# Which event frees a slot of a two-slot weight ring, and where four modulation units stand in its order

**Trace summary.** The page is one execution under the profiler, slowest core; times in us unless marked ns, Lnnn a source line. Parts: engine busy times, 40 slices in busy tenths (PEclk is TensorE's granted clock), DMA queues, the critical chain, the costliest instruction groups (busy, mean ns, idle before and its releaser), DMA issues.

```text
span 1991.2 us, 28659 instructions
## 1 busy us (share of the span) xinstructions
PE 1801.4 (90%) x11642; PEld 1382.7 (69%) x11642; DVE 1222.2 (61%) x1605; ACT 489.6 (25%) x734; POOL 684.9 (34%) x383
## 2 busy tenths in 40 slices
PE   5999867898979999999889999989889996899998
PEld 4888536776747777777567787877667774566665
DVE  6959446653568888888630395738643544467664
ACT  3121324432021010100221211211143013344443
POOL 2765000001416666666335553005332663000000
PEclk9999658998879999999899999569899998899999
DMA  4222321121123222222312221002211234588884
GB/s 200 102 89 85 127 85 45 46 89 65 43 107 137 85 91 99 84 88 102 105 44 85 85 85 64 1 0 85 101 46 61 85 137 171 205 341 335 331 325 173
DMA packets 34067, 230.49 MB, mean 116 GB/s; under 512 B 4132, under 2 KB 4388, under 8 KB 8232
## 3 DMA queue, kind: packets, MB, share of 16 engines
q1 hardware_dynamic: 30240, 214.48, 29.7%
q10 hardware_dynamic: 2136, 10.24, 1.3%
q0 software_dynamic: 1584, 4.21, 0.6%
HBM read 220.98 MB, written 9.50 MB: 116 GB/s over the span
## 4 chain that ended last, share of the span: by engine, by line
PE 74%; DVE 13%; DMA 4%; ACT 4%; issue 3%; POOL 1%; SPq 0%; DVEq 0%; ACTq 0%; POOLq 0%
PE psum L386 72%; DVE arena L1505 4%; DVE arena L1511 4%; DMA arena<-units 2%; ACT arena L1147 2%; PE psum L390 1%; DVE arena L1508 1%; DMA normed<-units 1%; ACT L1147 1%; DVE tiny L1519 1%; DVE expert_lo L1505 1%; ACT expert_hi L1147 1%; DMA weight_ring<-units 1%; ACT tiny L1147 0%; DMA arena<-x 0%
## 5 line engine op out<-in xcount | busy, mean ns | idle before, releaser
L1147 ACT ACTIVATE arena<-psum 128x512 f32<-128x512 f32 (+4 forms) x295 | 148.9, 520 | 894.0 <-PE psum L386 781.2
L386 PE MATMUL psum<-arena 64*64 64x64 f32 (+5 forms) x2908 | 264.4, 284 | 40.6 <-DVE arena L1505 25.9
L386 PEld LDWEIGHTS psum<-arena 64*64 64x64 f32 (+3 forms) x2908 | 186.4, 168 | 101.0 <-issue 47.4
L386 PE MATMUL psum<-normed_hi,w_in_hi 128*128 128x512 f32 x512 | 203.9, 398 | 14.0 <-DVE in_lo L1505 8.0
L386 PE MATMUL psum<-normed_hi,w_in_lo 128*128 128x512 f32 x512 | 202.4, 395 | 0.0
L386 PE MATMUL psum<-in_lo,w_in_hi 128*128 128x512 f32 x512 | 202.0, 395 | 0.0
L1511 DVE SCALAR_TENSOR_TENSOR arena<-arena,fixed_data 128x512 f32<-128x512 f32 x134 | 190.5, 1422 | 13.5 <-DVE arena L1508 0.2
L1505 DVE TENSOR_TENSOR arena<-arena,psum 128x512 f32<-128x512 f32 (+2 forms) x200 | 110.7, 588 | 131.7 <-PE psum L386 83.2
L2321 POOL TENSOR_TENSOR w_ff_lo<-weight_ring,w_ff_hi 128x1024 fp32r<-128x1024 f32 x66 | 166.6, 2524 | 5.5
L2321 POOL TENSOR_TENSOR w_in_lo<-weight_ring,w_in_hi 128x1024 fp32r<-128x1024 f32 x64 | 163.5, 2555 | 5.3
L1505 DVE TENSOR_TENSOR arena<-arena 128x512 f32<-128x512 f32 (+3 forms) x200 | 143.2, 727 | 13.5 <-PE psum L386 5.6
(11 more groups left out here) (226 smaller groups left out, 3571.1 us busy)
## 6 DMA issues: line engine op xcount, KB each, us to landing
weight_ring<-units SPq DMA_DIRECT2D x124, 1024.0 KB, 4.9
arena<-units SPq DMA_DIRECT2D x55, 1024.0 KB, 7.5
normed<-units SPq DMA_DIRECT2D x20, 1024.0 KB, 8.4
slots<-arena ACTq DMA_DIRECT2D x7, 516.0 KB, 5.0
arena<-slots SPq DMA_DIRECT2D x7, 516.0 KB, 5.8
fixed_data<-fixed ACTq DMA_DIRECT2D x1, 2944.0 KB, 11.9
arena<-x SPq DMA_DIRECT2D x4, 512.0 KB, 5.9
arena<-bias_rows ACTq DMA_DIRECT2D x2, 896.0 KB, 5.6
```

What stands on the lines that cost most here:

```text
L386: return nc.tensor.matmul(o, l, r, start=start, stop=stop)
L1147: return nc.scalar.activation(o, i, func, **kw)
```

**Old kernel.**

| what | value |
|---|---|
| time, median of 3 runs | 1993.12 us (1986.49 to 1999.49) |
| time of the profiled execution | 1993.12 us |
| its span in the profile | 1991.2 us |
| TensorE matmul busy | 1801.4 us (90%) |
| VectorE busy | 1222.2 us (61%) |
| GpSimd busy | 684.9 us (34%) |
| ScalarE busy | 489.6 us (25%) |
| share of the chain of waits: TensorE, VectorE, DMA | 74%, 13%, 4% |
| ring loads | 124 of 1024 KB, 4.9 us median from issue to landing |
| mean granted TensorE clock | 0.922 of full speed |

**Task.**

```python
# first block
p  = rms_norm(x) @ w_in                      # SSD and RWKV-7 mixers on p
h  = x + rms_norm(mixers(p) @ w_out)
u  = causal_conv(rms_norm(h) @ ffn_w_up)     # gated, d_ff = 2816
h  = h + rms_norm((silu(u_gate) * u_value) @ ffn_w_down)
# second block
mod = silu(c) @ w_mod + b_mod                # 1024 x 6144: shifts, scales, gates
h1 = rms_norm(h) * (1 + sc1) + sh1
h  = h + gt1 * hybrid_mixer(h1 @ w_in2, ...)
h2 = rms_norm(h) * (1 + sc2) + sh2
h  = h + gt2 * hier_moe(h2)
```

**Patch.** A new semaphore, `weights_used`, counts units whose first use is done: the first matmul on a modulation unit, or the first chunk's high part of a split unit. The load of unit u waits until unit u - 1 has been so counted, in place of waiting until unit u - 2 is fully split or its row is copied out. The pairs of late modulation units move ahead of the first unit of the projection that follows them, and GpSimd waits for the second row of the pair before it splits that unit. The loads become six loops without special cases.

```diff
--- before.py
+++ after.py
@@ -28,7 +28,7 @@
 N_MOD = 6 * D // 256
 W_MOD_UNIT = 14
 N_MOD1 = 20
-W_MOD2_UNITS = (W_MOD_UNIT + N_MOD1 + 5, W_MOD_UNIT + N_MOD1 + 7 + 33)
+W_MOD2_UNITS = (W_MOD_UNIT + N_MOD1 + 4, W_MOD_UNIT + N_MOD1 + 4 + 2 + 33)
 CH = 64
 NC = T // CH
 EXP_HALF = 0.6065306597126334
@@ -462,6 +462,8 @@
                         k = 2 * j + r
                         last = mm(o[32 * j:32 * j + 32, 0:256], csil[:, k:k + 1].to_broadcast([P, 32]), w[:, k, :],
                                   r == 0, r == 1)
+                        if r == 0 and j == 0:
+                            last.then_inc(sem("weights_used"), 1)
                 close(last, "mod_rows", i)
 
             def last_modulation(g):
@@ -2303,6 +2305,10 @@
                 v = 16 * (u // RING + 1)
                 pool.wait_ge(sem(f"weights{u % RING}_loaded"), v if it is None else it * (16 * per // RING) + v)
 
+            def unit_begun(u, it=None, per=0):
+
+                pool.wait_ge(sem("weights_used"), u + 1 if it is None else it * per + (u + 1))
+
             def split_unit(weights, i, it=None):
 
                 u, q = unit[0] + i, chunk[0] + 2 * i
@@ -2317,16 +2323,20 @@
 
                         pool.sem_inc(sem("chunk_waited"), 1)
                     first = nc.gpsimd.tensor_scalar(hi, raw, 1.0, 1.0, ALU.mult, ALU.mult)
-                    ch.link(first)
+                    if c == 0:
+
+                        first.then_inc(sem("weights_used"), 1)
+                        unit_begun(u, it, 2)
+                    else:
+                        ch.link(first)
                     nc.gpsimd.tensor_tensor(lo, raw, hi.bitcast(F32), ALU.subtract).then_inc(sem("split_ready"), 1)
 
-            def split_units(weights, n, between=0):
+            def split_units(weights, n):
 
                 split_unit(weights, 0)
-                unit[0] += between
                 times = (n - 1) // 2
                 with pool.Fori(0, times) as it:
-                    ch.enter(it, 4)
+                    ch.enter(it, 2)
                     split_unit(weights, 1, it)
                     split_unit(weights, 2, it)
                 ch.leave(times)
@@ -2347,10 +2357,12 @@
             filled(pool, "ry_w", 3)
             split_units(w_out1, 4)
 
-            filled(pool, "mix", KT - 1)
-            split_units(w_ff, 3 * NF, 2)
-            filled(pool, "ffn_down", ("last", 0, KT - 1))
-            split_units(w_in2, 18, 2)
+            unit[0] += 2
+            filled(pool, "mod_rows", N_MOD1 + 1)
+            split_units(w_ff, 3 * NF)
+            unit[0] += 2
+            filled(pool, "mod_rows", N_MOD1 + 3)
+            split_units(w_in2, 18)
 
             pool.wait_ge(sem("gla_out_ready"), 4)
             split_units(w_br[0], 2 * 6)
@@ -2378,49 +2390,26 @@
                 sp.dma_start(A(XT + t * D, D), x[t * P:(t + 1) * P, :]).then_inc(sem("x_loaded"), 16)
             for u in range(RING):
                 sp.dma_start(ring[:, u, :], units[u, :, :]).then_inc(sem(f"weights{u}_loaded"), 16)
+            def stream(first, end, skip):
+
+                pairs = (end - first) // RING
+                with sp.Fori(0, pairs) as i:
+                    for j in range(RING):
+
+                        sp.wait_ge(sem("weights_used"), RING * i + (first + j - RING + 2))
+                        sp.dma_start(ring[:, (first + j) % RING, :],
+                                     units[bass.ds(RING * i + (first + j + skip), 1), :, :].rearrange("a p n -> (a p) n"))\
+                            .then_inc(sem(f"weights{(first + j) % RING}_loaded"), 16)
+                for u in range(first + RING * pairs, end):
+                    sp.wait_ge(sem("weights_used"), u - RING + 2)
+                    sp.dma_start(ring[:, u % RING, :], units[u + skip, :, :]).then_inc(sem(f"weights{u % RING}_loaded"), 16)
+
             end1 = W_MOD_UNIT + N_MOD1
-            mods = dict([(W_MOD_UNIT + i, i) for i in range(N_MOD1)] +
-                        [(W_MOD2_UNITS[g] + j, N_MOD1 + 2 * g + j) for g in range(2) for j in range(2)])
-
-            def place_of(u):
-
-                if u in mods:
-                    return W_MOD_UNIT + mods[u]
-                return u + sum(1 for m in range(N_MOD1, N_MOD) if W_MOD_UNIT <= u < W_MOD2_UNITS[(m - N_MOD1) // 2])
-
-            def halves_split(u):
-
-                return 2 * (u + 1 - sum(1 for m in mods if m <= u))
-
-            def load_unit(u):
-
-                before = u - RING
-                if before in mods:
-                    emptied(sp, "mod_rows", mods[before])
-                else:
-                    sp.wait_ge(sem("split_ready"), halves_split(before))
-                sp.dma_start(ring[:, u % RING, :], units[place_of(u), :, :]).then_inc(sem(f"weights{u % RING}_loaded"), 16)
-
-            def stream(first, end):
-
-                times = (end - first) // RING
-                with sp.Fori(0, times) as i:
-                    for j in range(RING):
-                        u = first + j
-                        sp.wait_ge(sem("split_ready"), i * (2 * RING) + halves_split(u - RING))
-                        sp.dma_start(ring[:, u % RING, :],
-                                     units[bass.ds(RING * i + place_of(u), 1), :, :].rearrange("a p n -> (a p) n"))\
-                            .then_inc(sem(f"weights{u % RING}_loaded"), 16)
-                for u in range(first + RING * times, end):
-                    load_unit(u)
-
-            stream(RING, W_MOD_UNIT)
-            for u in range(W_MOD_UNIT, W_MOD2_UNITS[0] + 4):
-                load_unit(u)
-            stream(W_MOD2_UNITS[0] + 4, W_MOD2_UNITS[1])
-            for u in range(W_MOD2_UNITS[1], W_MOD2_UNITS[1] + 4):
-                load_unit(u)
-            stream(W_MOD2_UNITS[1] + 4, W_EXP_UNIT)
+            stream(RING, end1, 0)
+            stream(end1, W_MOD2_UNITS[0], 4)
+            for g in range(2):
+                stream(W_MOD2_UNITS[g], W_MOD2_UNITS[g] + 2, end1 + 2 * g - W_MOD2_UNITS[g])
+                stream(W_MOD2_UNITS[g] + 2, (W_MOD2_UNITS[1], W_EXP_UNIT)[g], 2 - 2 * g)
 
             def load(o, u, name):
                 src = units[u, :, :] if isinstance(u, int) else units[bass.ds(u, 1), :, :].rearrange("a p n -> (a p) n")
```

**After the run.** Run time went up by 0.83%.

The changed kernel takes 2012.74 us (median of 16 runs, 2004.48 to 2019.62); the kernel before takes 1996.18 us in the same comparison (16 runs, 1986.49 to 2000.70). The ratio is 1.0083, 95% interval [1.0065, 1.0100]: 16.6 us slower. The execution traced after took 2005.91 us, near the low end of its spread, and the one traced before 1993.12 us, so the two traces show 12.8 us of the 16.6.

What follows compares the result with a forecast made beforehand. The prediction took TensorE to bound the kernel (90% busy, 74% of the chain of waits). Its terms, -3.6 + 2 + 1.3 + 1, gave about +0.7 us; it forecast 1994 us, from 1985 to 2002.

Steps and rivals of the forecast that it cites:

- the terms for both causes: Split beside VectorE's updates: about 1 us at either place; later loads: +1.3 us at second modulation row, up to +1 us in last RWKV group.
- The long projections lose nothing by the later release: Long projections: a load takes 4.7 us from issue to use, TensorE works some 19 us per unit, so later release costs nothing.
- TensorE's wait of 4.20 us for the second late modulation unit goes: Before the up and second projections: the 4.20 us wait goes, winning at most 1.8 us each, -3.6 us at most.
- The moved split may eat about 1 us at either place: Before both projections: GpSimd's split, now beside VectorE's residual updates, may eat about 1 us of the gain at either place.
- The second early row comes 1.3 us later: Early modulation: the second row, begun 3.49 us after the first, must wait about 4.7 us plus a matmul: +1.3 us.
- The last rows of the mixers lose up to 1 us: Last RWKV group: levels 4.50 us apart, one modulation each, a little under the load's time: up to +1 us over three.
- The strongest way to a slower end: All 20 modulation rows lose about 1.3 us each, as the first pair does: TensorE pays 26 us, time 2019 us.

**Why the prediction was wrong.**

The change made the kernel 16.6 us slower (ratio 1.0083) where about +0.7 us was forecast, with a range that ended at 2002 us. Two causes make it up, about half each, and taking both away brought the kernel back to 1.0005 of its old time (95% interval [0.9988, 1.0022]). That the loss stayed under 1%, which was given a chance of 0.94, does not support the working out: the terms for both causes were two to four times too small.

The first cause is the order. The projection's first unit is now loaded and split after the late modulation rows, and so GpSimd's four split instructions run beside VectorE's residual updates, which are on the chain to the end. The two engines take turns: an update of 0.69 us took 2.83 us, and the stretch around the updates grew from 18.75 to 24.35 us ahead of the up projection and from 17.85 to 23.94 us ahead of the second block's projection. With the early rows' loads repaired, holding the split back until the updates were done took 2002.78 us down to 1995.73 us: 7 us. That is less than the 11.7 us of the one trace. The price differs between executions, probably with the moment at which the split begins: where it began 10.85 us after the first reciprocal the stretch grew by 5.60 us, where it began 11.11 us after, by 1.9 us.

The second cause is the release rule, among the 20 early modulation rows. A load may start only when the unit before has been begun. Most of these rows lie 5.7 us or more apart, but four need their units in quicker succession, the second row 3.5 us after the first and each of the last three 4.5 us after the one before, and a load takes about 4.9 us. Putting the old rule back for these loads and the next four brought the ratio from 1.0083 to 1.0038, 9 us by those two ratios; with the old order and the new rule the kernel still took 2003.91 us against 1994.27.

The executions differ in TensorE's mean granted clock too, from 0.914 to 0.929 of full speed, and the time follows it (the changed kernel took 2019.62 us at 0.914 and 2004.48 us at 0.924), so a comparison at equal clock is a second way to weigh the causes. Mean times of the executions at 0.919 to 0.920:

| kernel | us (executions) |
|---|---|
| before the change | 1997.31 (7) |
| changed | 2011.84 (6) |
| new rule, old order | 2004.33 (3) |
| changed, split held back | 2004.36 (2) |
| changed, early loads under the old rule | 2006.73 (3) |
| changed, both repairs | 1996.88 (4) |

Taking away the collision alone, by either way, gains 7.5 us, taking away the late loads alone 5.1 us, and both together 15.0 us. With so few executions, on different chips, each of these is good to about 2 us (estimated from their spread).

Point by point:

- *The long projections lose nothing by the later release, as TensorE works 19 us on a unit.* Right within the interval, but not by that number. With both repairs they still had the new rule, and the ratio was 1.0005; in the changed kernel GpSimd waits for a load only at the very first unit and at the first unit of the two later projections. The 19 us are a misreading: in the trace before, GpSimd starts on a half unit every 5.5 to 5.6 us in the loops (1024.23, 1029.72 and 1035.22 us in the second block's projection), so a unit lasts 11 us, still more than a load's 4.9 us.
- *TensorE's wait of 4.20 us for the second late modulation unit goes, worth at most 1.8 us at each place.* Wrong in its first half. The wait was 4.40 us after the change, because the new rule releases that load at the first matmul of the first late unit, whatever the order. The forecast applied the rule to the early pair and forgot it for the late ones. The second half was not tested: with the new order and the old rule the wait was gone, but the collision had taken its place and the stretch was 25.12 us. In the kernel before, the chain of waits does run through that load (4.66 us) and the matmuls behind it.
- *The moved split may eat about 1 us at either place.* This is the step that was mis-sized most: 5.60 and 6.09 us at the two places in the traced pair, and about 7 us for both together in the timed runs. The overlap was foreseen; its price of 1 us was put without a source, and what the overlap does was not worked out. Four split instructions last 1.04 + 2.66 + 1.04 + 2.36 = 7.1 us (estimated from the trace before), and if VectorE can do little in that time, the bill per place is several microseconds. The price stood in the trace before: in the loop of the FFN, at 948.30 us, two of VectorE's SCALAR_TENSOR_TENSOR beside a GpSimd split took 3.56 us, where one alone takes 0.74 us:

```profile
947.96 2.46 POOL L2321 TENSOR_TENSOR w_ff_lo<-weight_ring,w_ff_hi 128x1024 fp32r<-128x1024 f32 x1
...
948.30 3.56 DVE L1511 SCALAR_TENSOR_TENSOR arena<-arena,fixed_data 128x512 f32<-128x512 f32 x2
```

- *The second early row comes 1.3 us later.* It came 2.56 us later (6.05 against 3.49 us), and 2.1 to 2.2 us later in the two other traces with the new rule there.
- *The last rows of the mixers lose up to 1 us.* First to fourth row: 17.16 us after, and 13.5 us in each of the three experiments in which these loads had the old rule, so the loss is 3.7 us. (The trace before has 15.03 us, as TensorE's granted clock was 0.50, the lower of its two levels, from 434 to 439 us, and the first row's matmuls took 1.93 us in place of 1.07.)
- *The strongest way to a slower end: all 20 early rows wait 1.3 us each.* Three of them waited, 4.9 us together. The collision, one of the two causes, was not among the ways to a slower end.

What stays open is a part of the second cause. In the three traces that have late early loads, the second early row and the last three come 5.6 to 6.2 us later in sum (estimated from 3.49 us and 13.5 us without late loads), and the executions at equal clock give 5.1 us (late loads taken away) and 7.0 us (late loads alone against the kernel before), where the ratios give about 9 us. The mean granted TensorE clock over the runs was 0.919 to 0.920 of full speed in these three kernels and 0.922 in the kernel before and with the early loads repaired, so about 3 us of the 9 (estimated as the difference) go with the clock. Whether the waits lower it is not shown: the kernel with the old rule and the new order had 0.920 too, with no late load among the early rows.

**What to carry to other kernels.**

Before moving work of GpSimd, look at which VectorE instructions will run beside it; if they read two tensors from SBUF and lie on the chain to the end, the moved work can count nearly in full: 7.1 us of split (estimated) cost 5.6 to 7.1 us at five of the six places traced here, and 1.9 us at the sixth. A rule that frees a slot of a two-slot ring only when the next unit is begun leaves one unit's processing time for a load: it was free where a unit lasted 11 us and cost a wait where units followed each other in under 5 us. Check a new release rule at every place where it holds, not only where the diff draws the eye, and try each half of such a change alone.

**What the runs showed of the hardware.**

VectorE's instructions with two SBUF inputs and GpSimd's instructions took turns, whole instruction by whole instruction: beside the split in the changed kernel each slowed VectorE instruction ended 0.54 to 0.56 us after one of GpSimd's, a VectorE TENSOR_TENSOR of 0.69 us took 2.83 us beside a GpSimd TENSOR_TENSOR of 2.66 us, and a GpSimd TENSOR_SCALAR of 1.04 us took up to 2.18 us. VectorE's reciprocal, with one SBUF input, took 3.35 us beside the split and without it, and ScalarE's squares took 0.63 us throughout. The Trainium skill ("SBUF — State Buffer", section "Who interferes with whom") says that a VectorE instruction with two SBUF inputs contends with a GpSimd instruction that reads SBUF, that one with at most one such input, outside the two-port modes, does not, and that the loser is blocked for the whole instruction; the trace agrees on each of the three, with the numbers above.
